# A 1-core block kernel: gated layers on unscaled rows, the row factor applied with silu and product, first loads reordered

## The diff under test

The transposes of both gated layers now read the rows `H` directly. The row's factor, the inverse root, comes in later: as the scale of silu and as a factor of the product. Both of those operations are split by tile, since each tile has a factor of its own. The squares that the factor needs are computed after the turned rows' copies. Tile 1 is turned after the first weight block in the first layer and after the third in the second. The first loads are put in another order, and the broadcast row gain is loaded after the fourth weight block. In the second layer the low parts of tile 0 stand ahead of the sum of tile 1.

```diff
     def _(sp):
         sp.dma_start(H[:, 0, :], x[0:P, :]).then_inc(x_in, 16)
+        sp.dma_start(COLS[:], cols).then_inc(const_in, 16)
+        sp.dma_start(RING[:, 0, :], stream[0]).then_inc(loaded[0], 16)
+        sp.dma_start(RING[:, 1, :], stream[1]).then_inc(loaded[1], 16)
         sp.dma_start(H[:, 1, :], x[P:SEQ, :]).then_inc(x1_in, 16)
-        sp.dma_start(RING[:, 0, :], stream[0]).then_inc(loaded[0], 16)
-        sp.dma_start(COLS[:], cols).then_inc(const_in, 16)
-        for n in range(1, SLOTS):
+        for n in range(2, SLOTS):
             sp.dma_start(RING[:, n, :], stream[n]).then_inc(loaded[n], 16)
...
-        pool.dma_start(ROWG[:], rows[0].partition_broadcast(P)).then_inc(row_in, 16)
...
+        pool.wait_ge(loaded[SLOTS - 1], 16)
+        pool.dma_start(ROWG[:], rows[0].partition_broadcast(P)).then_inc(row_in, 16)
...
     def _(act):
...
-                act.activation(SG[:, parity, :, :],
-                               PAIR[parity].rearrange("p (t n) -> p t n", t=TT)[:, :, 0:256],
-                               ACT.Silu).then_inc(silu_done, 1)
+                for tt in range(TT):
+                    last = act.activation(SG[:, parity, tt, :], PAIR[parity][:, tt * 512:tt * 512 + 256], ACT.Silu,
+                                          scale=ROW_FACTOR[:, tt:tt + 1])
+                last.then_inc(silu_done, 1)
...
             split(b + PB, PB)
+            act.wait_ge(factor_ok, 2 * f + 2)
             silu(0, 0)
...
+        act.wait_ge(const_in, 16)
+        highs(0, "ffn1", 0)
+        split(0, 4)
+        highs(0, "ffn1", 1)
         act.wait_ge(x_in, 16)
         pre_square(0, H, 0)
         act.wait_ge(x1_in, 16)
         pre_square(0, H, 1)
-        split(0, 1)
-        act.wait_ge(const_in, 16)
-        highs(0, "ffn1", 0)
-        split(1, 1)
-        highs(0, "ffn1", 1)
-        split(2, 2)
...
         post_square(2, 0)
-        split(b + 4, 2)
+        split(b + 4, 3)
+        highs(6, "ffn2", 0)
+        post_square(2, 1)
+        split(b + 7, 1)
+        highs(6, "ffn2", 1)
         updated_square(6, 0, 4)
-        post_square(2, 1)
-        highs(6, "ffn2", 0)
         updated_square(6, 1, 4)
-        split(b + 6, 1)
-        highs(6, "ffn2", 1)
-        split(b + 7, 1)
         ffn_up("ffn2_up", 1)
...
     def _(dve):
...
+        def row_factor(k, tt):
+
+            dve.wait_ge(rms_ok, 2 * k + tt + 1)
+            dve.reciprocal(ROW_FACTOR[:, tt:tt + 1], STAT[:, 4 + tt:5 + tt]).then_inc(factor_ok, 1)
...
-                dve.tensor_tensor(HN[:, parity, :, :], SG[:, parity, :, :],
-                                  PAIR[parity].rearrange("p (t n) -> p t n", t=TT)[:, :, 256:512],
-                                  ALU.mult).then_inc(hidden_done, 1)
+                for tt in range(TT):
+                    last = dve.scalar_tensor_tensor(HN[:, parity, tt, :], PAIR[parity][:, tt * 512 + 256:tt * 512 + 512],
+                                                    ROW_FACTOR[:, tt:tt + 1], SG[:, parity, tt, :], ALU.mult, ALU.mult)
+                last.then_inc(hidden_done, 1)
...
-        dve.wait_ge(x_in, 16)
-        scaled(0, H, 0)
-        dve.wait_ge(x1_in, 16)
-        scaled(0, H, 1)
-        split(0, 1)
         dve.wait_ge(const_in, 16)
         lows(0, "ffn1", 0)
-        split(1, 1)
+        split(0, 4)
         lows(0, "ffn1", 1)
-        split(2, 2)
+        row_factor(0, 0)
+        row_factor(0, 1)
...
         post_add(2, 0, 1.0)
-        split(b + 4, 1)
-        updated_scale(6, 0, 4)
-        split(b + 5, 1)
+        split(b + 4, 2)
+        lows(6, "ffn2", 0)
+        split(b + 6, 1)
         post_add(2, 1, 1.0)
-        lows(6, "ffn2", 0)
-        updated_scale(6, 1, 4)
-        split(b + 6, 2)
+        split(b + 7, 1)
         lows(6, "ffn2", 1)
+        row_factor(6, 0)
+        row_factor(6, 1)
         ffn_up("ffn2_up", 1)
...
         def turn_tile(k, tt):
-            pe.wait_ge(xn_ok, 2 * k + tt + 1)
+            if k == 0:
+                pe.wait_ge(ident_ok, 1)
+                pe.wait_ge(x1_in if tt else x_in, 16)
+            elif k == 6:
+                pe.wait_ge(h_done, 5 + tt)
+            else:
+                pe.wait_ge(xn_ok, XN_OK[k] + tt + 1)
+
+            rows = H if k in (0, 6) else XN
             for kt in range(KT):
-                last = pe.transpose(xt_psum(k, tt)[:, kt, :], XN[:, tt, kt * P:(kt + 1) * P], IDENT[:])
+                last = pe.transpose(xt_psum(k, tt)[:, kt, :], rows[:, tt, kt * P:(kt + 1) * P], IDENT[:])
...
         turn_tile(0, 0)
-        turn_tile(0, 1)
-        ffn_up("ffn1_up", 0, 0, None)
+        ffn_up("ffn1_up", 0, 0, 0)
...
         turn_tile(6, 0)
-        ffn_up("ffn2_up", 1, 6, 1)
+        ffn_up("ffn2_up", 1, 6, 2)
```

More of the change, by code:

```diff
@@ L67 @@
 HG_CHUNK = 32
+XN_OK = {k: 2 * sum(j not in (0, 6) for j in range(k)) for k in range(9)}
 TAIL = 4
@@ L132, in build @@
     STAT = sb("stat", [P, 64], 93.75)
+    ROW_FACTOR = STAT[:, 12:14]
     XAK = sb("xa_kT", [P, 8, SEQ], 97)
@@ L295, in build @@
     act_chain, dve_chain = sem("act_chain"), sem("dve_chain")
-    eps_ok, rms_ok, xn_ok = sem("eps_ok"), sem("rms_ok"), sem("xn_ok")
+    eps_ok, rms_ok, xn_ok, factor_ok = sem("eps_ok"), sem("rms_ok"), sem("xn_ok"), sem("row_factor_ok")
     xt_ps, xt_high, xt_low = sem("xT_psum"), sem("xT_high_done"), sem("xT_low_done")
@@ L443, in _ @@
         pool.wait_ge(iota_ok, 1)
-        pool.wait_ge(xn_ok, 18)
+        pool.wait_ge(xn_ok, XN_OK[8] + 2)
         pool.memset(GE[:, 105:, :], 1.0).then_inc(slots_one, 1)
@@ L1048, in ffn_up @@
             split(b + PB, PB)
+            dve.wait_ge(factor_ok, 2 * f + 2)
             hidden(0, 0)
@@ L1327, in _ @@
                 scaled(3, YS, 1, 2, log=True)
-                dve.wait_ge(xn_ok, 8)
+                dve.wait_ge(xn_ok, XN_OK[3] + 2)
             elif k in (2, 3):
```

## What the kernel has to compute

```python
def rmsnorm(x, g):
    x32 = x.astype(jnp.float32)
    y = x32 * lax.rsqrt(jnp.mean(x32 * x32, axis=-1, keepdims=True) + EPS)
    return (y * g.astype(jnp.float32)).astype(x.dtype)

def swiglu(h, w_gu, w_down):
    gu = h @ w_gu
    g, u = jnp.split(gu, 2, axis=-1)
    return (jax.nn.silu(g) * u) @ w_down

f = swiglu(rmsnorm(h, ffn1_pre_g[l]), ffn1_w_gu[l], ffn1_w_down[l])
h = h + 0.5 * rmsnorm(f, ffn1_post_g[l])
...
h = h + rmsnorm(c, xa_post_g[l])
f = swiglu(rmsnorm(h, ffn2_pre_g[l]), ffn2_w_gu[l], ffn2_w_down[l])
```

## Where the time went without the edit

| what | value |
|---|---|
| time, median of 3 runs | 1734.08 us (1733.23 to 1735.01) |
| the profiled execution's own time | 1730.03 us |
| its span | 1728.3 us |
| TensorE busy | 1684.5 us (97%) |
| VectorE busy | 1161.5 us (67%) |
| ScalarE busy | 932.5 us (54%) |
| mean granted TensorE clock | 0.991 |
| TensorE busy, 27.65 to 160 us (first gated layer after its first panel) | 132.35 of 132.35 us |
| TensorE busy, 540 to 572 us (head of the second gated layer) | 24.54 of 32 us, granted clock 0.89 |
| TensorE busy, 572 to 744 us (the rest of that layer) | 172.00 of 172.00 us |

### Its profile

The page is one execution under the profiler, slowest core; times in us unless marked ns, Lnnn a source line. Parts: engine busy times, 40 slices in busy tenths (PEclk is TensorE's granted clock), DMA queues, the critical chain, the costliest instruction groups (busy, mean ns, idle before and its releaser), DMA issues.

```text
span 1728.3 us, 30294 instructions
## 1 busy us (share of the span) xinstructions
PE 1684.5 (97%) x10344; PEld 1505.4 (87%) x10344; DVE 1161.5 (67%) x1757; ACT 932.5 (54%) x1536; POOL 113.4 (7%) x105
## 2 busy tenths in 40 slices
PE   7999999989998999999989999999999999999998
PEld 6888898889897788879889999999999988888887
DVE  5555687487665555467654899978888766666664
ACT  5445646476655544456444444466666655555544
POOL 0000004000000000010010000112222200000000
PEclk9999999999999999999999999999999999999999
DMA  7555554224544555544354546444444365555653
GB/s 260 186 188 183 172 184 138 95 98 134 164 165 137 180 182 185 192 158 160 122 183 139 178 159 206 158 159 142 137 139 140 134 205 191 192 191 194 193 194 122
DMA packets 78814, 286.79 MB, mean 166 GB/s; under 512 B 8864, under 2 KB 9120, under 8 KB 78624
## 3 DMA queue, kind: packets, MB, share of 16 engines
q1 hardware_dynamic: 77888, 282.27, 49.4%
q0 software_dynamic: 864, 3.67, 0.6%
HBM read 284.86 MB, written 1.05 MB: 165 GB/s over the span
## 4 chain that ended last, share of the span: by engine, by line
PE 91%; DVE 5%; ACT 3%; issue 1%; DMA 0%; POOL 0%; SPq 0%; ACTq 0%; DVEq 0%; POOLq 0%
PE ps L1702 27%; PE ps L1704 27%; PE ps L1703 27%; PE ps L2262 3%; DVE w_low L988 1%; ACT w_high L481 1%; PE ps L1709 1%; PE ps L1791 1%; DVE xT_low L1022 0%; DVE tmp L1073 0%; ACT xn L497 0%; PE ps L2228 0%; DVE h L1075 0%; PE ps L2072 0%; PE ps L1934 0%
## 5 line engine op out<-in xcount | busy, mean ns | idle before, releaser
L988 DVE TENSOR_TENSOR w_low<-ring,w_high 128x1024 fp32r<-128x1024 f32 x532 | 654.1, 1232 | 341.6 <-ACT w_high L481 339.8
L481 ACT ACTIVATE w_high<-ring 128x1024 fp32r<-128x1024 f32 x532 | 559.3, 1055 | 317.2 <-PE ps L1704 311.0
L1702 PE MATMUL ps<-xT_high,w_high 128*128 128x256 f32 x1600 | 461.1, 288 | 1.9 <-DVE xT_low L1022 1.9
L1703 PE MATMUL ps<-xT_high,w_low 128*128 128x256 f32 x1600 | 453.5, 283 | 0.0
L1704 PE MATMUL ps<-xT_low,w_high 128*128 128x256 f32 x1600 | 453.5, 283 | 0.0
L1702 PEld LDWEIGHTS ps<-xT_high,w_high 128*128 128x128 f32 x1600 | 307.7, 192 | 4.3 <-DVE w_low L988 2.3
L1703 PEld LDWEIGHTS ps<-xT_high,w_low 128*128 128x128 f32 x1600 | 307.9, 192 | 0.7 <-issue 0.5
L1704 PEld LDWEIGHTS ps<-xT_low,w_high 128*128 128x128 f32 x1600 | 307.5, 192 | 0.0
L1702 PE MATMUL ps<-w_high,expert_w_high 128*128 128x512 f32 x512 | 199.4, 389 | 0.0
L1704 PE MATMUL ps<-w_low,expert_w_high 128*128 128x512 f32 x512 | 199.2, 389 | 0.0
L1703 PE MATMUL ps<-w_high,expert_w_low 128*128 128x512 f32 x512 | 199.2, 389 | 0.0
(11 more groups left out here) (361 smaller groups left out, 2072.0 us busy)
## 6 DMA issues: line engine op xcount, KB each, us to landing
ring<-in_stream SPq DMA_DIRECT2D x532, 512.0 KB, 3.4
row_gain<-in_rows POOLq DMA_DIRECT2D x4, 512.0 KB, 4.4
h<-in_x SPq DMA_DIRECT2D x2, 512.0 KB, 4.3
mem_sb<-in_mem SPq DMA_DIRECT2D x1, 1024.0 KB, 11.2
keys_sb<-in_keys POOLq DMA_DIRECT2D x1, 1024.0 KB, 5.1
out<-result SPq DMA_DIRECT2D x2, 512.0 KB, 2.6
last_gain<-in_rows POOLq DMA_DIRECT2D x1, 512.0 KB, 5.9
cols<-in_cols SPq DMA_DIRECT2D x1, 78.5 KB, 7.1
```

Of the source, the lines that this page charges most:

```text
L481: act.activation(WH[:, n % SLOTS, :], RING[:, n % SLOTS, :], ACT.Copy).then_inc(w_high, 1)
L988: dve.tensor_tensor(WL[:, n % SLOTS, :], RING[:, n % SLOTS, :], WH[:, n % SLOTS, :].bitcast(F32), ALU.subtract).then_inc(w_split, 1)
L1702: pe.matmul(out, high, w_hi, start=start, stop=False, skip_group_check=True)
L1703: pe.matmul(out, low, w_hi, start=False, stop=False, skip_group_check=True)
```

## On the chip

Run time stayed within half a per cent, down by 0.36%.

The changed kernel takes 1726.55 us (median of 6, 1722.22 to 1728.04) beside 1733.65 us (median of 6) for the kernel before: a ratio of 0.9964, 95% interval 0.9953 to 0.9975, so 7.1 us or 0.4% faster. The profiled execution of it took 1728.04 us and its span is 1726.3 us. That is the longest of its six, while the profiled execution of before (1730.03 us) was shorter than any of the six it is compared with. So the two traces differ by only 2.0 us, and where the medians and the traces differ has to be read with care.

The account below looks back on a forecast made before the run. TensorE was taken to bound the kernel, busy 1684.5 of 1728.3 us. From 1734.1 us, 2 for the opening and 6.6 for the second gated layer's head were subtracted, giving 1725.5 us, range 1722.0 to 1730.5.

Parts of the forecast that it names:

- the sum: Whole kernel: 1734.1 us before, less 2 for the opening and 6.6 for the second layer's head, gives 1725.5 us.
- the head of the second gated layer: Start of the second gated layer: waits fall 4.8 from 7.4 us, half clock mostly vanishes, panel ends 6.6 us earlier.
- Inside the layers: Within the gated layers: TensorE never waits, VectorE and ScalarE idle between weight blocks, so splitting silu and product costs nothing.
- The later second sum: Second layer's head: the second sum ends near 558.3 us instead of 555.9, and TensorE waits about 1.3 us for it.
- The opening: First gated layer's head: first product about 10.4 us instead of 11.3, first panel ends 2.7 us earlier, counted as 2.
- the deduction of 0.7 us: Opening: 2.7 us counted as 2, because TensorE idles some 4 us before the first product and may stay longer at half clock.

## Looking back

### Why the prediction was right

The forecast was 1725.5 us (1722.0 to 1730.5), faster; the time is 1726.55 us. The direction and the size hold; two terms of the sum were off in size, and the sum left out what the clock does later in the kernel.

The main cause of the outcome is the head of the second gated layer. With the second layer's part of the change alone the kernel took 1725.9 us beside 1732.6 us, a ratio of 0.9969 (0.9957 to 0.9981). TensorE's waits there fell from 7.4 to 2.4 us, and its half-clock stretch (products 0.43 us apart instead of 0.23) vanished: the granted clock from 540 to 575 us rose from 0.90 to 1.00.

- Inside the layers TensorE never waits, so splitting silu and product by tile should be free: held. From 27.65 to 160 us TensorE is busy 132.35 of 132.35 us in both kernels, with 606 products each. Silu became two operations, 0.84 us together instead of 0.58, and the product two of 0.48 us instead of one of 0.68, and TensorE did not wait for them.
- The head of the second gated layer should gain 6.6 us, 4.8 of waits and most of the 2.4 us of half clock: the mechanism held, the size was slightly low. It gained 7.5 us (197.36 to 189.91 us from ScalarE's first square on the result of the cross attention to that on the result of the second gated layer), 5.0 us of it waits. With the second sum put back ahead of the first tile's low parts, the first product's wait grew from 1.5 to 4.1 us, the half clock came back, and the kernel took 3.5 us more. The later second sum cost the 0.9 us wait of tile 1's transposes, forecast as 1.3.
- The opening should gain 2.7 us, of which 2 were counted for fear of more half clock: it gained 1.5 us. The first product came at 10.37 us as forecast (10.4), but its whole first block ran at half clock after 3.9 us of waiting, six products 0.43 us apart instead of 0.23, which is 1.2 us. Half clock was the right reason for the deduction, and the deduction of 0.7 us was too small.
- The sum took what the two heads gain as gained in the end and put the later half clock at nothing: this is the step that failed, though it cost little. The heads gained 9.0 us together, the medians 7.1 (95% interval about 4 to 8). In the traces the stretch from the first square on the result of the first gated layer to that on the cross attention's took 2.7 us more (349.3 to 352.0 us), at unchanged waits, since TensorE stood longer at half clock behind the same places: granted clock 0.66 instead of 0.83 at 250 to 260 us, and 0.66 instead of 0.77 at 365 to 380 us. With the first layer's part of the change alone this returned in full in the trace, 352.0 us.

How far it reaches into the timed executions is less sure. The first layer's part alone was worth 1.4 us in the medians (0.9988, 0.9978 to 0.9999), and what the clock took there, estimated as span times one minus the clock, was 18.2 us, no more than the 18.4 of the kernel before. Yet the second layer's part alone reached 1725.9 us and the whole change 1726.3 us beside it, so the opening's 1.5 us do not show on top of it; the scatter of the executions leaves room for them. With 1.6 or 3.2 us of useless products added behind the opening's panel the kernel took 1726.0 and 1726.2 us, and the clock took 15.2 and 14.1 us instead of 16.7: most of the added work was made up by less half clock. That the forecast time came within 1.1 us owes something to luck: the opening gained 0.5 us less than was counted and the second head 0.9 us more, and the kernel before measured 1733.65 us where the sum starts from 1734.1.

What stays open: why the half-clock stretches change their length. In the traces up to 4.2 us more went after the second gated layer (from the square on its result to the end 985.6 to 989.9 us over all kernels). Of that, 1.4 us came and went between two traces of the same kernel, and the rest was there in both traces of the changed kernel and in the one with the order put back (988.5 to 989.9 us), and absent in all others, the two delayed ones among them. Executions of the changed kernel reach from 1721.7 to 1729.3 us, and no trace of a short one of it was taken. The order of the first loads was not tried apart from the unscaled rows in the opening, nor, in the second gated layer, the unscaled rows apart from turning tile 1 after the third weight block instead of the first.

### What to carry to other kernels

A per-row factor commutes with the product behind it. Taking it out of the path between a sum and the next transposes closes a hole of TensorE there, and placing the first tile's low parts ahead of the second tile's sum closes more; together 7.5 us for one layer here. Where TensorE is the bound, look for the price of a hole twice: in the wait itself, and in the products behind it. Here those behind holes of 3.3 and 4.1 us in this head were at half clock, and those behind holes of 1.5 and 2.6 us were not.

A gain of a microsecond or two early in a long kernel can be undone by a different length of later half-clock stretches, as 1.5 us gained here met 2.7 us lost in the traces. Compare the times between the same events in both traces before you believe that a gain reaches the end, and test it with a small useless delay.

### What was unexpected of the hardware

Useless work of up to 3.2 us on the bounding engine cost nothing that the times show: 1726.0 and 1726.2 us beside 1726.3 us. The clearest place of a changing half-clock stretch is at the end of 48 products of 16 columns: TensorE is never idle there, and still falls to half clock. Whether the narrow products bring that about was not tested. Timeline of TensorE in the kernel before:

```profile
249.36 0.17 PE L1702 MATMUL ps<-w_dt_high,xT_high 128*128 128x16 f32 x1
...
254.64 0.71 PE L1702 MATMUL ps<-w_high,xT_high 128*128 128x512 f32 x1
...
258.13 0.41 PE L1704 MATMUL ps<-w_low,xT_high 128*128 128x512 f32 x1
```

and in the changed kernel, which reaches the same products 1.45 us earlier:

```profile
247.91 0.17 PE L1710 MATMUL ps<-w_dt_high,xT_high 128*128 128x16 f32 x1
...
252.89 0.36 PE L1710 MATMUL ps<-w_dt_high,xT_high 128*128 128x16 f32 x1
...
253.53 0.77 PE L1710 MATMUL ps<-w_high,xT_high 128*128 128x512 f32 x1
...
259.65 0.40 PE L1712 MATMUL ps<-w_low,xT_high 128*128 128x512 f32 x1
```

A product of 512 columns that starts 0.43 us after its neighbour is at 1.2 GHz, one 0.23 us after it at 2.4 GHz. The half-clock stretch ends at 258.1 us in one and at 259.6 us in the other, it is the longer one in the kernel that is earlier, and of the 1.45 us nothing is left when it ends: the next group of work begins at 261.78 and 261.94 us. With a delay of 3.2 us the clock between 250 and 260 us was back at 0.83. In all six traces of kernels with the changed opening, two of them with useless products added behind it, the stretch ended between 259.4 and 260.0 us, though the narrow products began anywhere from 247.9 to 251.2 us; in both traces with the opening of before it ended between 258.1 and 258.5 us. So in these traces the end stayed where it was when the work ahead of it was moved, and it differed with the opening; why was not found.

The Trainium skill, "TensorE: Matmul & The Clock Gate", Part 1: The HAM clock gate, says that the gate's observation is free-running and does not restart with the kernel, so that the same kernel sees different numbers of slow matmuls. These runs agree in that the length of a stretch changed with a shift of the program alone (granted clock 0.66 to 0.83 from 250 to 260 us with the delay of 3.2 us); the two traces of one kernel, though, had the same stretches in four of five places.
